# Forward keys transposed by DMA into their buffer, and y of three of four heads transposed by DMA, in a bidirectional gated-linear-attention block

### Which function is being tuned?

```python
D_MODEL, BATCH, SEQ = 1024, 8, 4096
GLA_HEADS, GLA_DK, GLA_DV, CHUNK = 4, 128, 256, 64

def gla_direction(q, k, v, g, strict):          # one scan direction, chunk by chunk
    b = jnp.cumsum(g, axis=3)
    ...
    att = where(mask, (q * exp(b - b_ref)) @ (k * exp(b_ref - b)).T, 0)
    o_intra = att @ v
    k_out = k * jnp.exp(b_last - b)
    def step(state, inp):
        o = qc @ state
        state = dc[..., None] * state + kc.T @ vc   # decayed keys against values
        return state, o
    ...

def hybrid_mixer(h, ...):
    proj = h @ w_in                              # q, k, v, z_a, low-rank gates, conv parts
    o = o_fwd + flip(o_bwd)                      # both directions
    y_a = rmsnorm_per_head(o) * gla_norm_g * silu(z_a)
    y_c = b_gate * conv3(c_gate * h_c) * silu(z_c)
    return concatenate([y_a, y_c]) @ w_out

out = rmsnorm(x + hybrid_mixer(rmsnorm(x)), final_g)
```

### What was edited?

The forward keys kf are transposed by SyncE with DMAs, 128x128 at a time, straight into ktokf; TensorE transposes and VectorE copies the backward keys alone. VectorE waits for the four DMAs of a group before it writes kf again, and TensorE waits for all of a head before the first forward product. The y of the first three heads is transposed from ytok into ystg by two DMAs a chunk; a buffer of ytok is written again after its DMAs have landed, and the store of ystg waits for the eight of its group. The last head's y is transposed as before. In the last head, more of the early output matmuls are put ahead of the forward products, and the first load of yt is issued three groups before the end of the stage.

```diff
-            if n % 2 == 0 and n >= 2:
+            if n % 2 == 0 and n >= 2 and h == NH - 1:
                 number(5, ("Y", h * 16 + (n - 2) // 2))
...
-                EARLY_AT = {0: (18, 26), 1: (26, 34), 2: (34, 42)}
+                EARLY_AT = {0: (26, 32), 1: (32, 37), 2: (37, 42)}
...
                         for j in range(4):
-                            e.transpose(psh[:, b, j * 128:(j + 1) * 128], kb[:, j * 128:(j + 1) * 128], ident[:])
-                        for j in range(4):
-                            ins = e.transpose(psh[:, b, 512 + j * 128:512 + (j + 1) * 128], kf[:, j * 128:(j + 1) * 128], ident[:])
+                            ins = e.transpose(psh[:, b, j * 128:(j + 1) * 128], kb[:, j * 128:(j + 1) * 128], ident[:])
...
                     q_proj(r0)
-                    if h:
-                        y_transposes(16 * h - 2)
                     gates(r0)
                     if h:
                         chunk_out(h - 1, NT - 1)
                     k_proj(r0)
-                    if h:
-                        y_transposes(16 * h - 1)
...
-                        out_early(0, 9)
+                        out_early(0, 13)
...
-                        out_early(9, 18)
+                        out_early(13, 26)
...
+                        if n == 0:
+                            e.wait_ge(s_kt, 64 * NG * (h + 1))
                         e.matmul(ps[:, b, 0:256], lhsT=ktokf[:, n, :], rhs=v[:, n, :], start=True, stop=True).then_inc(full_s[b], 1)
...
-                        if n % 2 == 0 and n >= 2 and (n < NT - 2 or h == NH - 1):
+                        if n % 2 == 0 and n >= 2 and h == NH - 1:
                             y_transposes(16 * h + (n - 2) // 2)
...
                 def k_decays(r):
                     e.wait_ge(*full(("k", r)))
                     e.wait_ge(s_Ei, r + 1)
+                    if r:
+                        e.wait_ge(s_kt, 64 * r)
...
                 def key_copies(r):
-                    g = group_of(r)
                     e.wait_ge(*full(("T", r)))
-                    e.tensor_copy(out=ktokb[:], in_=psh[:, 0, 0:512].rearrange("p (j d) -> p j d", j=4))
-                    e.tensor_copy(out=ktokf[:, 4 * g:4 * g + 4, :],
-                                  in_=psh[:, 0, 512:1024].rearrange("p (j d) -> p j d", j=4)).then_inc(free_s[0], 1)
+                    e.tensor_copy(out=ktokb[:], in_=psh[:, 0, 0:512].rearrange("p (j d) -> p j d", j=4)).then_inc(free_s[0], 1)
...
                     if i >= 4:
-                        e.wait_ge(*full(("Y", (i - 4) // 2)))
+
+                        if i >= (NH - 1) * NT + 4:
+                            e.wait_ge(*full(("Y", (i - 4) // 2)))
+                        else:
+                            e.wait_ge(s_ytr[i % 4], 32 * (i // 4))
...
+                def transpose_keys(r):
+
+                    e.wait_ge(*free(("k", r)))
+                    if r % NG == 0 and r:
+                        e.wait_ge(*full(("S", r // NG * NT - 2)))
+                    for j in range(4):
+                        e.dma_start(out=ktokf[:, 4 * group_of(r) + j, :], in_=kf[:, j * 128:(j + 1) * 128], transpose=True).then_inc(s_kt, 16)
+
+                def transpose_y(i):
+
+                    n, q = i % NT, i // 4
+                    e.wait_ge(*free(("O", i)))
+                    if n % 4 == 0 and q >= 2:
+                        e.wait_ge(s_yst[q % 2], 16 * (q // 2))
+                    for j in range(2):
+                        e.dma_start(out=ystg[q % 2][:, j, (n % 4) * 128:(n % 4 + 1) * 128],
+                                    in_=ytok[i % 4][:, j * 128:(j + 1) * 128], transpose=True).then_inc(s_ytr[i % 4], 16)
+
+                def store_y(q):
+                    h, g = q // NG, q % NG
+                    for j in range(4):
+                        e.wait_ge(s_ytr[j], 32 * (q + 1))
+                    e.dma_start(out=yT_v[:, 2 * h:2 * h + 2, g * 512:(g + 1) * 512], in_=ystg[q % 2][:]).then_inc(s_yst[q % 2], 16)
...
                 for h in range(NH):
                     r0 = h * NG
                     if h:
-                        store_y(16 * h - 1)
-                    for r in range(r0, r0 + NG - 2):
+                        transpose_y(h * NT - 2)
+                        transpose_y(h * NT - 1)
+                    for r in range(r0, r0 + NG):
+                        transpose_keys(r)
+                        if r == NH * NG - 3:
+                            load_yt(0)
+                        if r >= r0 + NG - 2:
+                            continue
                         store_t2(r)
+                        if h and r == r0:
+                            store_y(h * NG - 1)
...
                         for n in range(NT):
+                            if 0 < n < NT - 1:
+                                transpose_y(h * NT + n - 1)
...
                             if n % 4 == 2 and n >= 6:
-                                store_y(16 * h + (n - 4) // 2)
+                                store_y(h * NG + (n - 6) // 4)
...
-                load_yt(0)
                 e.dma_start(out=fg[:], in_=final_g_d.partition_broadcast(128)).then_inc(s_fg, 16)
```

More of the change, by code:

```diff
@@ L101, in build @@
         for j in range(NG + 1):
-            if j == 0 and h:
-                number(5, ("Y", h * 16 - 1))
             if j < NG:
@@ L233, in build @@
         s_t2ld = [sem("t2_loaded%d" % i) for i in range(2)]
+        s_kt = sem("fwd_keys_transposed")
+        s_ytr = [sem("y_transposed%d" % i) for i in range(4)]
         s_yst = [sem("ystg_stored%d" % i) for i in range(2)]
@@ L405, in vz_proj @@
                                 if which == "vz_hi":
-                                    e.wait_ge(*free(("Y", 16 * h - 1) if h else ("x", NT - 1)))
+                                    e.wait_ge(*free(("O", NT * h - 1) if h else ("x", NT - 1)))
                                 elif h:
@@ L864, in y_evac @@
                 def y_evac(m):
-                    h, m1 = divmod(m, 16)
-                    g = m1 // 2
-                    i = h * NG + g
+                    m1 = m % 16
                     e.wait_ge(*full(("Y", m)))
                     src = psh[:, 5, 0:512].rearrange("p (j t) -> p j t", j=2)
[L870 to L875, removed]
+                    e.tensor_copy(out=y3[:, :, m1 * 256:(m1 + 1) * 256], in_=src).then_inc(free_s[5], 1)
                 def fwd_state(h, n):
@@ L913, in _ @@
                         y_gate(h * NT - 2)
-                        y_evac(16 * h - 2)
                         conv_taps(U_END[h] - 2)
@@ L917, in _ @@
                         conv_taps(U_END[h] - 1)
-                        y_evac(16 * h - 1)
                     scans(r0)
@@ L945, in _ @@
                         for n in range(NT - 1):
-                            if n % 2 and n >= 3:
-                                y_evac(16 * h + (n - 3) // 2)
                             if n < NT - 1:
```

### What did one profiled run look like?

One profiled execution on the slowest core, in us unless ns is written; L12 is line 12 of the kernel. 1 busy time (PEld: TensorE's weight loads), 2 busy tenths in 40 slices (PEclk: granted clock), 3 DMA queues, 4 the chain that ended last, 5 costly groups with the idle time before them and its releaser, 6 DMA issues.

```text
span 1197.2 us, 23353 instructions; the slowest of 8 cores (1194.4 to 1197.2 us)
## 1 busy us (share of the span) xinstructions
PE 1146.5 (96%) x6260; PEld 571.7 (48%) x6384; DVE 786.5 (66%) x1313; ACT 693.7 (58%) x1549; POOL 450.1 (38%) x688
## 2 busy tenths in 40 slices
PE   3899999999999999999999999999999999999995
PEld 2444444445555444555544454545444555554442
DVE  4578777766766776676677775676767655554333
ACT  5688667765555777555557774556777534442221
POOL 4034343236555232565542336645342422320000
PEclk9999999999999999999999999999999999999998
DMA  9567233105242110273410105545363647677762
GB/s 226 133 148 176 62 69 69 45 19 90 66 94 71 37 54 37 33 118 80 98 45 37 53 19 79 108 112 167 94 114 107 194 142 232 207 223 226 250 203 85
DMA packets 65007, 132.29 MB, mean 110 GB/s; under 512 B 5872, under 2 KB 38896, under 8 KB 64624
## 3 DMA queue, kind: packets, MB, share of 16 engines
q1 hardware_dynamic: 49600, 97.04, 26.0%
q0 software_dynamic: 15280, 33.76, 15.8%
HBM read 101.61 MB, written 46.14 MB: 123 GB/s over the span
## 4 chain that ended last, share of the span: by engine, by line
PE 87%; DMA 4%; DVE 3%; ACT 3%; issue 2%; POOL 1%; SPq 0%; DVEq 0%; ACTq 0%; POOLq 0%
PE ps L286 32%; PE ps L358 18%; PE ps L411 17%; PE ps L397 4%; PE ps L391 4%; DMA wc<-w_cv 2%; PE ps L444 1%; PE ps L454 1%; PE ps L330 1%; PE ps L335 1%; PE ps L502 1%; DMA xt<-x 1%; PE ps L333 1%; PE ps L314 1%; PE ps L430 1%
## 5 line engine op out<-in xcount | busy, mean ns | idle before, releaser
L286 PE MATMUL ps<-hT,wc 128*128 128x512 bf16 x1990 | 459.3, 380 | 8.3 <-DMA wc<-w_cv 5.3
L286 PEld LDWEIGHTS ps<-hT,wc 128*128 128x128 bf16 x2048 | 198.6, 98 | 222.5 <-issue 11.9
L411 PE MATMUL ps<-whd,hT 128*128 128x512 bf16 x1003 | 230.1, 379 | 1.2
L358 PE MATMUL ps<-wo,yt 128*128 128x512 bf16 x873 | 202.0, 379 | 1.3
L1108 POOL TENSOR_SCALAR sf<-T,Dall 128x256 bf16<-128x256 f32 x124 | 114.3, 922 | 193.1 <-DVE T L887 179.6
L411 PEld LDWEIGHTS ps<-whd,hT 128*128 128x128 bf16 x1024 | 99.4, 98 | 115.6 <-issue 7.7
L1100 POOL TENSOR_SCALAR sbs<-T,Dall 128x256 bf16<-128x256 f32 x124 | 113.3, 925 | 75.9 <-DVE T L861 74.2
L358 PEld LDWEIGHTS ps<-wo,yt 128*128 128x128 bf16 x896 | 87.6, 98 | 98.2
L1072 POOL TENSOR_TENSOR yc<-t,sgz 128x512 bf16<-128x512 f32 x64 | 84.5, 1320 | 124.1 <-DVE t L753 124.1
L737 DVE TENSOR_TENSOR sgz<-ps,sgz 128x512 f32<-128x512 f32 x64 | 44.3, 692 | 115.6 <-ACT sgz L573 115.6
L551 ACT ACTIVATE junk_o<-ps 128x256 bf16<-128x256 f32 x128 | 48.7, 380 | 116.3 <-PE ps L335 108.4
(11 more groups left out here) (105 smaller groups left out, 1868.2 us busy)
## 6 DMA issues: line engine op xcount, KB each, us to landing
xt<-x SPq DMA_DIRECT2D x32, 512.0 KB, 8.8
x<-x SPq DMA_DIRECT2D x32, 512.0 KB, 6.4
out<-r POOLq DMA_DIRECT2D x32, 512.0 KB, 5.4
t_scratch<-t2r SPq DMA_DIRECT2D x24, 512.0 KB, 2.7
t2r<-t_scratch SPq DMA_DIRECT2D x24, 512.0 KB, 4.8
wc<-w_cv POOLq DMA_DIRECT2D x32, 256.0 KB, 7.0
yT_scratch<-yc SPq DMA_DIRECT2D x64, 128.0 KB, 2.3
yt<-yT_scratch SPq DMA_DIRECT2D x16, 512.0 KB, 8.2
```

Source lines behind the costliest of these rows:

```text
L286: ins = e.matmul(ps[:, b, :], lhsT=wc[c % 2][:, part, k, :], rhs=hT[:, g, k, :], start=(k == 0), stop=(k == KC - 1))
L358: ins = e.matmul(ps[:, b, :], lhsT=lhsT, rhs=wo[:, wo_at(c), half * 512:(half + 1) * 512], start=(c == 8), stop=(c == 7))
L411: ins = e.matmul(ps[:, b + j, :], lhsT=hT[:, group_of(r), k, tt * 128:(tt + 1) * 128], rhs=whd[:, k, 256:768], start=(k == 0), stop=(k == ...
```

### What were the times without the change?

| | before |
|---|---|
| time, median of 3 runs | 1199.44 us (1199.23 to 1200.16) |
| the profiled execution's own time | 1198.8 us |
| its span, slowest core | 1197.2 us (cores: 1194.4 to 1197.2) |
| TensorE matmul (PE) busy | 1146.5 us, 96% |
| TensorE weight load (PEld) | 571.7 us, 48% |
| VectorE (DVE) | 786.5 us, 66% |
| ScalarE (ACT) | 693.7 us, 58% |
| GpSimd (POOL) | 450.1 us, 38% |
| granted TensorE clock, mean of each core | 0.995 to 0.997 |
| DMA | 132.29 MB, mean 110 GB/s |
| chain that ended last | PE 87%, DMA 4%, DVE 3%, ACT 3% |

### Faster or slower?

Run time stayed within half a per cent, down by 0.38%.

The changed kernel took 1196.22 us (median of 20 runs) beside 1200.64 us of the kernel before on the same chips. The ratio of the comparable runs is 0.9962, 95% interval 0.9952 to 0.9972: 4.6 us faster, by the interval 3.4 to 5.8 us. The forecast was 28 us, from 1199.4 to 1171.

A forecast was written before the change was run, and what follows sets the result against it. TensorE was taken to bound both changed stages; removing 12.4 us of key transposes and 18.5 us of y transposes, 30.9 us, gives 1199.4 - 30.9 = 1168.5 us. With 3 us allowed for waits: 1171 us, range 1164 to 1194.

The forecast's parts named there:

- TensorE bounds both stages.: Where a head's keys and outputs are made, TensorE is busy 79.4 of 80 us and 152.6 of 155 us.
- Each transpose takes 97 ns, 30.9 us in all.: TensorE loses 128 forward-key transposes, 12.4 us, and 192 y transposes, 18.5 us, about 97 ns each by busy time.
- Nearly all comes off the end; 3 us are given back.: Of 30.9 us, nearly all shortens the kernel; 3 us allowed for waits on exposed chains and the transfers' tail.
- over 11 us: Key buffer has a whole group, 48 projection matmuls of 0.231 us and more, before it is written again.
- The transfers' tail before the first forward product of each head.: Before each head's first forward product, waiting for transfers gives back some gain, within the 3 us allowed.
- Latencies of up to 10 us are hidden for y.: A y buffer has about three chunks before it is written again, so DMA latencies up to 10 us are hidden.
- If each DMA takes 3 us, y sets the pace: 1300 us.: Serial transposing DMAs make y's chunks 6 us, 1.4 us more in each of 93; chance of slower 0.19.
- A chunk is 4.6 us or so.: In the output stage, a chunk costs TensorE 16 matmuls of 0.231 us and some short ones.

### Why the prediction of 1171 us was wrong

The main cause: taking the transposes off TensorE was worth 19.6 us and not 31, and 15 us of that were given back in three places where transfers were issued or landed later than the kernel's buffers allow. With nothing put in the transposes' place the kernel took 1180.3 us (0.9837 of the kernel before); as changed it took 1196.2 (0.9962); with the three waits removed, and all transposing DMAs kept, 1179.4 (0.9832), of which about 1 us is due to a scaling of w_out that this run leaves out.

*"TensorE bounds both stages."* Right. Without waits, each of the first two heads' chunk stages shortened by 3.2 us, from 117.0 to 113.8 (from the first gated y to the 31st, on every core alike), about what 60 transposes of 55 ns make.

*"Each transpose takes 97 ns, 30.9 us in all."* This step failed first. It divided the group's busy time by its count. Busy time is the union of overlapping intervals, and a run of four short matmuls carries the tail of the pipeline in it: 0.39 us busy, while the next matmul starts after 0.22 us. The price of a transpose is the start-to-start time, 55 ns, and 320 of them make 17.6 us; the kernel with all of these transposes left out gained 19.6 (17.8 to 21.2). The Trainium skill, "TensorE: Matmul & The Clock Gate", section "Wait — 56ns, not 53.3ns?", gives 55.6 ns from start to start for 128 columns at the full clock; the trace agrees with its 55 ns.

*"Nearly all comes off the end; 3 us are given back."* This step failed second: 15 us were given back. They went in three places:

- Keys. The prediction allowed the key buffer "over 11 us" before it is written again. From the second group of a head on that is right, 12 us; between a head's first two groups VectorE wrote kf 8.2 to 8.6 us apart in the kernel before, and with four issues of 1.2 us and more, and landings of up to 8.5 us in the first head, where conv weights load beside them, the DMAs took longer. On three cores VectorE waited 3.6 to 3.9 us there and TensorE 3.1 to 3.5 us, with the lower clock behind the gap, and on a fourth TensorE waited 1.8 us; in the last head, where they landed after up to 9.9 us, TensorE waited 1.1 to 1.8 us on four cores. With a second kf buffer alone the kernel took 1193.2 us (0.9945).
- w_out. In the third head ScalarE scales parts of w_out through one staging buffer, one part every two chunks. Those two chunks shrank from 8.0 to 7.8 us, and the part's round trip (scaling, issue of the next load, landing) grew to their length and past it: in a queue that each transpose holds for 1.2 us, the next load was issued 1.2 to 3.2 us after six of seven scalings, in place of 0.5, while it landed as fast as before (median 4.1 us, before 4.3, on the slowest core of the changed kernel). On that core ScalarE waited 14.6 us in place of 0.9, fell behind, and every engine after it did; at the head's end TensorE stood for 2.4 us on every core, and the clock fell behind it on seven of eight. The prediction looked at no other user of SyncE's queue. With the scaling left out the kernel took 1189.9 us (0.9910). With a part every three chunks instead the third head's gap went, though the transposing DMAs and the scaling stayed; the three parts that this pushed into the last head cost no less there (0.9996). A shorter issue alone was not enough: with the transfers issued by ScalarE some loads landed later, after up to 8.1 us in place of 6.0, and nothing was gained (0.9984). Why they landed later stays open.
- Residual tiles. The first tiles of x for the output are loaded behind the transposes of the last keys and the second load of yt; VectorE waited up to 6.0 us at 950 us and TensorE 1.4 to 3.8 us on five cores, where TensorE never waited in the kernel before. This was never changed alone; with it, the second kf buffer and the issue by ScalarE the kernel took 1189.4 us (0.9913), so its own share is only inferred.

The clock made the longer gaps dearer. After a gap of 3.46 us on TensorE, sixteen matmuls took 5.30 us in place of 3.62, and four of those microseconds had a granted clock of 0.57. Behind gaps of 1.1 to 1.9 us in the changed kernel it stayed at 1.00. And the slowest of eight cores sets the time: which stalls a core met differed, the fastest core ended at 1180.9 us, the slowest at 1194.2. So the second kf buffer, though it took waits of 3.1 to 3.5 us and the lower clock behind them from three cores, gained only 2 to 3 us.

*"The transfers' tail before the first forward product of each head."* It cost nothing in the changed kernel: TensorE waits for no key there on any core.

*"Latencies of up to 10 us are hidden for y."* Right: y's DMAs landed after 2.2 to 7.4 us on the slowest core, up to 10.4 on another, and no wait of VectorE on them is seen.

*"If each DMA takes 3 us, y sets the pace: 1300 us."* It didn't come. Two issues take 2.4 us of a chunk's 3.9. The 1309 ns that the Trainium skill's page "VectorE: DVE Perf Modes", section "The three transpose paths", gives is close to the 1.2 us that one issue holds the queue; it is not the time to landing (2.2 us at the least).

*"A chunk is 4.6 us or so."* It is 3.89 without transposes: sixteen long matmuls take 3.45 us of it and four short ones 0.44. The prediction took 3.7 us for the long ones and so left 0.9 for the short, both from busy times.

### What carries over to other kernels?

Price a short matmul by the start of the next instruction and not by its group's busy time over its count. Before moving work to a DMA queue, list every other transfer in that queue and every buffer that must turn round within a loop: a single buffer with 8 us for a round trip was enough before, and was not once the queue was held longer. A long gap cost the lower clock behind it as well. If a change gives much less than expected, run it with the replacement left out; that one run split this miss into 11 us of wrong price and 15 us of new waits.

### What did the runs show of the hardware that was not expected?

- A 128x128 transposing DMA from SBUF to SBUF holds SyncE's queue for 1.2 us at the median, and for over 2 us at times; in the second head those of the keys land after 2.3 us at the median, and in the last head, with 1 MB of w_out loading, after up to 9.9 us (12.0 with two kf buffers).
- Moving a load to another engine's queue did not make it land earlier: 512 KB of w_out landed after 6.0 us at the most in the third head of the changed kernel, where SyncE issued them (7.9 with two kf buffers), and after up to 8.1 us when ScalarE did. The Trainium skill, "DMA: Bandwidth & Descriptors", section "Issuing engines are not separate DMA queues", says that a second issuing engine saves only issue time, since all use the same 16 DMA engines; these landings agree with it.
- Eight matmuls that take 1.89 us at 2.4 GHz (granted clock 1.00) took 3.39 us right after a gap of 2.39 us, in a stretch of 10 us with a granted clock of 0.85; in the kernel before TensorE had no such gap there, and the clock stayed at 1.00.
